# Identity products that nobody reads, in front of three waits of TensorE in a two-layer encoder trunk

### What is the reference?

```python
# layer 0, mixer: chunked gating heads (a_out) beside state-space groups (b_out)
y = (s5_scan(ug, ..., False) + s5_scan(ug, ..., True)) + d_skip * uf
y = gelu(y);  b_out = y * sigmoid(y @ w_glu)
x = x + g_m * (concatenate([a_out, b_out]) @ w_out)      # the output projection
x = x + g_f * ((silu(h @ w1) * (h @ w3)) @ w2)            # dense block
# layer 1: latent attention, then experts
logits = h @ w_router;  top 2 of 8 experts per token
xr = x_pad[row_tok]                                      # the token gather
yr = swiglu(xr, w1[e], w3[e], w2[e]) * row_gate;  y = segment_sum(yr, row_tok)
```

### What was edited?

`keep_going(b, n)` issues n products of the 128x128 identity by itself into the first 128 columns of bank b. Nothing reads them: the products that follow in the same bank begin with `start=True`. It is called ahead of the waits at three places: 12 products before `outputs(0)`, 10 before the output projection, 8 before the gather. No wait, load or other product is touched.

```diff
+            def keep_going(b, n):
+
+                for i in range(n):
+                    eng.matmul(bank[b][:, 0:P], ident, ident, start=True, stop=True, skip_group_check=True)
...
             def outputs(q):
 
                 y = bank[4 + q % 2]
+                if q == 0:
+                    keep_going(4, 12)
                 eng.wait_ge(taps_ready, QUADS)
...
+            keep_going(4, 10)
             eng.wait_ge(s_used, 1)
             eng.wait_ge(ab_ready, 2)
             project_item(("out", 0), ((out_weights(0), ab_tiles),), OUT_BANKS[0:2], 4, ...)
...
+                keep_going(0, 8)
                 for k in range(0, KD, 2):
                     for i in range(TT):
                         gather(0, GATHER_ORDER[k], i)
                         gather(0, GATHER_ORDER[k + 1], i)
```

### Where does the old version spend its time?

The page is one execution under the profiler, slowest core; times in us unless marked ns, Lnnn a source line. Parts: engine busy times, 40 slices in busy tenths (PEclk is TensorE's granted clock), DMA queues, the critical chain, the costliest instruction groups (busy, mean ns, idle before and its releaser), DMA issues.

```text
span 1404.0 us, 25571 instructions
## 1 busy us (share of the span) xinstructions
PE 1303.9 (93%) x9600; PEld 732.0 (52%) x9601; DVE 475.4 (34%) x892; ACT 334.9 (24%) x578; POOL 93.0 (7%) x131
## 2 busy tenths in 40 slices
PE   5989899999999999989999989998997998899897
PEld 4776789999988697323333322332332332233234
DVE  5996746555566735232111010100110011011015
ACT  4652244333331616110111110110110111011014
POOL 0152000000000004000000000000000000000000
PEclk9989999999999999999999999999999999999999
DMA  9543977443374318999999999999999999999990
GB/s 395 228 177 131 367 305 292 179 180 114 150 317 161 158 61 361 410 430 428 397 428 380 429 430 428 415 429 427 413 429 429 428 415 429 427 414 429 429 409 31
DMA packets 33550, 466.42 MB, mean 332 GB/s; under 512 B 3728, under 2 KB 3856, under 8 KB 4816
## 3 DMA queue, kind: packets, MB, share of 16 engines
q1 hardware_dynamic: 33264, 464.56, 79.6%
q0 software_dynamic: 224, 0.97, 0.2%
HBM read 464.47 MB, written 1.05 MB: 332 GB/s over the span
## 4 chain that ended last, share of the span: by engine, by line
PE 69%; DMA 18%; DVE 5%; issue 1%; ACT 0%; DVEq 0%; SPq 0%; POOL 0%; ACTq 0%
PE psum L2167 23%; DMA ring<-in_moe 18%; PE psum L2232 10%; PE psum L1886 9%; PE psum L1915 5%; PE psum L2181 3%; PE psum L1846 3%; PE psum L1978 2%; PE psum L2225 1%; PE psum L2132 1%; PE psum L2246 1%; PE psum L1952 1%; PE psum L1596 1%; PE psum L1775 1%; PE psum L2063 1%
## 5 line engine op out<-in xcount | busy, mean ns | idle before, releaser
L2167 PE MATMUL psum<-ring 128*64 128x512 f32 x2016 | 449.5, 595 | 32.5 <-DMA ring<-in_moe 26.8
L2167 PEld LDWEIGHTS psum<-ring 128*64 128x64 f32 x2016 | 139.0, 137 | 313.7 <-issue 313.5
L1511 DVE TENSOR_TENSOR arena<-arena,psum 128x256 f32<-128x256 f32 x77 | 32.4, 421 | 498.3 <-ACT arena L917 496.0
L917 ACT ACTIVATE arena<-psum 128x256 f32<-128x256 f32 x77 | 29.6, 384 | 536.9 <-PE psum L2167 424.7
L1517 DVE TENSOR_TENSOR arena<-arena,psum 128x512 f32 x77 | 53.0, 688 | 217.3 <-PE psum L2232 198.5
L1235 DVE TENSOR_TENSOR ring_r<-ring,arena_r 128x1024 fp32r<-128x1024 f32 x72 | 84.1, 1221 | 51.3 <-ACT arena_r L790 51.1
L1886 PE MATMUL psum<-sq_r,arena_r 128*128 128x256 f32 x352 | 98.7, 280 | 1.5 <-PE psum L1915 1.5
L1886 PE MATMUL psum<-sq_r,ring_r 128*128 128x256 f32 x352 | 99.5, 283 | 0.0
L1886 PE MATMUL psum<-h_r,arena_r 128*128 128x256 f32 x352 | 98.8, 281 | 0.0
L562 POOL COPY ring<-arena 128x512 f32 x77 | 46.2, 616 | 753.8 <-PE psum L2167 640.5
L790 ACT ACTIVATE arena_r<-ring 128x1024 fp32r<-128x1024 f32 x72 | 71.2, 1050 | 67.4 <-PE psum L1915 52.4
(11 more groups left out here) (375 smaller groups left out, 1540.0 us busy)
## 6 DMA issues: line engine op xcount, KB each, us to landing
ring<-in_moe SPq DMA_DIRECT2D x168, 2048.0 KB, 19.4
ring<-in_pre SPq DMA_DIRECT2D x48, 2048.0 KB, 11.5
ring<-in_pre SPq DMA_DIRECT2D x5, 1024.0 KB, 6.0
ring<-in_pre SPq DMA_DIRECT2D x1, 1536.0 KB, 11.6
arena<-in_pa SPq DMA_DIRECT2D x1, 1154.0 KB, 5.7
x<-in_x SPq DMA_DIRECT2D x1, 1024.0 KB, 7.7
out<-h SPq DMA_DIRECT2D x4, 256.0 KB, 2.8
ring<-in_pre SPq DMA_DIRECT2D x1, 768.0 KB, 7.3
```

Of the source, the lines that this page charges most:

```text
L917: eng.activation(by_tile(act_e[:, s, :]), up_part(side, s, 0), ACT.Silu).then_inc(e_silu, 1)
L1511: eng.tensor_tensor(by_tile(act_e[:, s, :]), by_tile(act_e[:, s, :]), up_part(side, s, 1), ALU.mult)\
L2167: ins = eng.matmul(bank[UP_BANK[side][s]][64 * j:64 * j + 64, :], hg_now[:, side, s, 4 * h + k, :], w[:, k, j, :], start=h == 0 and k == 0 ...
```

### What were the times without the change?

| | value |
|---|---|
| time, median of 3 runs | 1406.54 us (1404.93 to 1408.13) |
| the profiled execution's own time / its span | 1406.05 us / 1404.0 us |
| PE (TensorE) busy | 1303.9 us, 93% |
| DVE (VectorE) busy | 475.4 us, 34% |
| ACT (ScalarE) busy | 334.9 us, 24% |
| mean granted TensorE clock | 0.987 |
| chain that ended last | PE 69%, DMA 18%, DVE 5% |
| PE waiting for DVE ahead of L1737 / L1846 / L2132, longest | 3.0 / 2.3 / 2.2 us |

### What did the forecast say?

It took TensorE, busy 27.53 of 28 us after the first place, as the bound there. Gains of 2.1 (first place), 1.7 (projection) and 2.6 (gather) sum to 6.4 us, less a little: 1400.6 us, range 1397.5 to 1404.5.

### What happened to the run time?

New time over old: 1.003, so close to no change.

| | before | after |
|---|---|---|
| median, 14 runs each | 1406.22 us (1403.63 to 1410.66) | 1411.00 us (1407.74 to 1415.38) |
| profiled execution / its span | 1406.05 / 1404.0 us | 1409.71 / 1407.6 us |
| mean granted clock in it | 0.987 | 0.991 |

The ratio is 1.003, 95% interval 1.0018 to 1.0043. In the profiled executions the mean clock went up, and the kernel became slower. Lines of the changed kernel stand 5 to 9 higher than before: 1744 for the first products of `outputs`, 1853 for the output projection, 2140 for the gather, and 1612 is the filler.

What follows compares the result with a forecast made beforehand.

Steps and rivals of the forecast that it cites:

- The clock stays up: At all three waits: with 1.2 to 1.5 us left idle after the fillers, the clock was expected to stay up.
- A product of 128 columns costs 0.118 us, the fillers end 1.2 to 1.5 us before the waits do: At the three waits: 12, 10 and 8 products fill 1.4, 1.2 and 0.9 us of 2.96, 2.28 and 2.16 us.
- the 1.7 us that the prediction passed on: Output projection: its work behind the wait takes half as long, and the whole 1.7 us saved reaches the end.
- After the first place most of 2.7 us passes to the end, since TensorE is busy 27.53 of 28 us: Behind the filler before `outputs(0)`: VectorE is busy only 15.35 us, so 2.1 us of the 2.7 saved is counted.
- 0.6 us, for the small products behind the first place: Behind the first place: allowance because the small products may still lose the clock once, leaving 2.1 of 2.7 us.
- a little: Whole kernel: an unsized deduction from the 6.4 us sum for waits that reopen.
- The gather gains 2.6 us: Gather: 3.1 us saved, less some 0.5 lost to the second selection matrix, which VectorE ends only then.
- The way to a slower end that was named: All three places: clock falls anyway, fillers at 1.2 GHz outlast waits, about 0.5 us each, 1408 us; slower had chance 0.04.

### Why was the prediction wrong?

**The main cause.** The change puts 12 products that nobody reads in front of `outputs(0)`, the first products of the state-space outputs. They keep TensorE's clock up in front of some 200 small passes and add 48 instructions, while two weight loads fill the DMA engines. TensorE then reaches a border in its code before the code is there and stands still for 1.8 to 2.0 us, which eats the gain. Behind the standstill the clock falls in long products that are on the path: the value tile there (products of 512 columns) took 8.6 to 9.7 us in the three kernels with such a standstill, and 7.1 where it was 0.36 us or none. Behind a longer wait for VectorE further on it falls in the gated half (`y @ w_glu`), which took 8.8 to 10.0 us in them and 7.15 before. It took 10.04 us with the weight loads late too, which used up the 2.3 us that the kept clock had gained until there. The numbers: with these 12 products alone the kernel took 1411.33 us against 1406.55, ratio 1.0028 of the 1.0030 of the whole change; with the same 12 products and the two loads issued some 11 us later it took 1406.75 against 1407.04, ratio 1.0000, with no standstill there. Moving the loads without a filler changed nothing (1406.84 us). That the standstill is a wait for code is read from two things: its place moved by 36 instructions when the filler had 36 fewer, and it ended 2.3 to 2.4 us after the start of a code packet in each of four kernels, a packet that came 2.5 us earlier with the loads out of the way. How much of the loss is the filler's own code and how much the higher speed at which the small products use code up is not settled: a filler of 12 instructions with the clock kept gave a ratio of 1.0011 (0.9998 to 1.0025), and 48 tiny instructions that were meant to let the clock fall kept it up and gave 1.0030.

**"The clock stays up": right at all three places.** The granted clock over 97 to 104, 164 to 169 and 537 to 544 us went from 0.55, 0.66 and 0.53 to 1.00 each, and the first products of `outputs` took 1.94 us instead of 3.63.

**"A product of 128 columns costs 0.118 us, the fillers end 1.2 to 1.5 us before the waits do": mis-sized by two.** That is the time of one pass, and a product of the identity in float32 is two. (By its own terms the range was 1.1 to 1.5.) The fillers took 2.84, 2.47 and 1.95 us. Two still fit into their waits, with 0.29 and 0.38 us left. The one before the output projection didn't: VectorE was done at 168.8 us and the projection began at 169.91, about 1 us late. Its first 32 passes then took 7.07 us instead of 8.83, so that of the 1.7 us that the prediction passed on some 0.7 was left. With this filler alone, 1408.37 us, a ratio of 1.0009 (0.9996 to 1.0021), is not told from no change.

**"After the first place most of 2.7 us passes to the end, since TensorE is busy 27.53 of 28 us": the step that failed.** A busy share of nearly one was taken for proof that the stretch gets as much faster as its work does. It didn't say that the code for the stretch would be there in time. The small products took 3.9 us instead of 6.5 with the filler at that place alone, but the value tile began at 107.49 us, and at 107.77 before: 1.77 us of standing still for code took the place of the gain. With the weight loads out of the way the stretch did pass its gain on, and the value tile began at 105.48.

**The clock was counted only where it had been low.** The prediction took away the low stretches next to the three waits. Against new ones it set 0.6 us, for the small products behind the first place, and "a little" for waits that reopen; for long products it had nothing. There they came back, in the changed kernel: the value tile took 9.71 us instead of 7.09, the products of the gated half 8.84 instead of 7.15. The Trainium skill, "TensorE: Matmul & The Clock Gate", Part 1, says that the point at which the clock changes shifts from run to run, as it depends on where the first matmul lands relative to the monitor, which keeps running by itself. The traces agree that such stretches shift: the one of the gather was there in some traces of kernels without a filler at that place and not in others. From the first gather product to the first expert product it took 18.7 us before, and in six other kernels with nothing at the gather 16.3, 17.2, 17.3, 17.3, 18.6 and 18.7. And in layer 1, at 410 to 425 us, behind waits of 0.7 to 0.8 us and in code that no kernel changed, the granted clock was 1.00 in four traces, that of before among them, and 0.77 to 0.89 in five. The kernel with three wide products was 1.9 us ahead of before behind the first 32 passes of the projection and 0.9 us late at the gather; it lost 2.6 us in this stretch.

**"The gather gains 2.6 us": right in one trace, too much for the median.** From its first product to the first expert product it took 16.3 us instead of 18.7, so 2.4 us less. But the mean of those seven kernels without a filler there is 17.7 us, so about 1.4 us is what the filler is worth on average, and with it alone the kernel took 1405.86 us against 1406.55, ratio 0.9993 (0.9981 to 1.0005), not told from no change.

**The way to a slower end that was named** (the clock falls all the same, the fillers outlast their waits by 0.5 us each, 1408 us) was not the one that came true: the clock held. By its own terms it was too dear as well, since fillers of 2.8, 2.4 and 1.9 us outlast waits of 2.96, 2.28 and 2.16 us at one place only, by 0.1 us.

### What carries over to other kernels?

Before filling a wait, ask what the work behind it needs besides the clock: here some 200 tiny passes used code faster than it arrived beside full weight queues. Waits that the profile puts down to "issue" between tiny products are the warning, and the kernel before had four of them between 123 and 150 us, 4.9 us in all, three of them beside a chain of 21.0 us on VectorE that ended later, where they cost nothing. Of the fillers tried, the one of few wide instructions lost least, though no filler was shown to gain. A low clock in one trace is not a loss in every execution, so take its price from several traces, and follow where the idle time goes next; here it came back in long products on the path. Measure the filler's length in passes against the shortest form of the wait, since one that outlasts it delays the work by what is over.

### What did the runs show of the hardware?

- TensorE's code arrives in blocks of 16 KB by DMA, and weight loads delay it, here by 2.5 and 2.7 us. With the two loads in flight (DMA share 0.99, 423 GB/s) TensorE stood 1.77 us at a border between blocks; with them out of the way (0.02) it didn't stop there. It goes on 2.3 to 2.4 us after the start of the packet. Some standstills stay without weight traffic beside them: 0.47 us at 123 us before, 1.16 us at 121 us with filler and the loads late.
- The stretch that ran out of code has 56 passes in 1.94 us and 128 in 2.00 us, each with a weight load of its own.
- With 1.53 us of tiny products in a wait of 3 us the granted clock over 97 to 104 us was 1.00, and with 2.96 us of idle time, in the kernel before, it was 0.55 (one trace each).
- Executions of the same kernel differ by up to 9 us (1402.56 to 1411.90 us in 34 runs of before), and stretches at the lower clock that come and go move a stage by 1.5 to 3 us from one trace to the next.
